# RWKV-7 block with a mixture of experts: y made with its features on the partitions, the head norm taken over partitions, the first gather of x issued in the routing stage

## The diff under test

y is made turned: 64 columns (pq, v or the state) are held and 128 tokens moved, into one bank with features on the partitions. The mean is not subtracted any more; v is turned by a product with a centring matrix instead of the identity, so that y comes out centred. The sum of squares of a head is a product over partitions (`lengths`), the root is taken by GpSimd as before, widened by lnx_g, turned (`turn_scales`) and multiplied in by VectorE (`scale_y`). Bonus and gate are made with features on the partitions too, y is gated straight into yT, and `turn_y` and its copy go. In the last tile these steps stand between the halves of the second output projection and ahead of VectorE's work on the residual. The ring loads now wait for the last gating by GpSimd. x_rows and index live in both stages, t_blocks lies in x_rows, the first gather is issued by GpSimd in the routing stage, and the experts stage splits x after one chunk of weights, not two.

```diff
+    c[:, CST["centre"]] = (s == t) - (s // HD == t // HD) / HD
...
+        x_rows = sb(whole, "x_rows", [P, D])
+        index = sb(whole, "index", [P, 1], I32)
...
-    t_blocks = sb(st, "t_blocks", [P, NT, H, B0])
+    t_blocks = x_rows[:, :].rearrange("p (j h c) -> p j h c", j=NT, h=H)
...
-        sp.wait_ge(sem("y_gated"), NT)
-        sp.dma_start(x_t[:, 1, :], x_rows[1]).then_inc(sem("x_in1"), 16)
-        sp.wait_ge(sem("y_out"), NT)
+        sp.wait_ge(sem("y_gated"), NT + 1)
+        sp.dma_start(x_t[:, 1, :], x_in[1]).then_inc(sem("x_in1"), 16)
...
-            hd = lambda t: t.rearrange("p (h d) -> p h d", h=H)
             wide = lambda t: t.rearrange("p (h o) -> p h o", o=1).broadcast_to([P, H, HD])
-            step = Chain(pool, sem("pool_norm"), j * 5)
-            pool.wait_ge(sem("bonus_read"), j + 2)
-            step(nc.gpsimd.tensor_tensor(y3, y3, rows[:, 1, :], ALU.add))
+            step = Chain(pool, sem("pool_norm"), j * 2)
             pool.wait_ge(sem("lnx_var"), j + 1)
             step(nc.gpsimd.tensor_tensor(rs, var, half[:, 0:H], ALU.pow))
-            step(nc.gpsimd.tensor_tensor(hd(y_b), hd(y_b), wide(rs), ALU.mult))
-            step(nc.gpsimd.tensor_tensor(y_b, y_b, rows[:, 0, :], ALU.mult))
-            step(nc.gpsimd.tensor_tensor(y_b, y_b, y3, ALU.add))
+            nc.gpsimd.tensor_tensor(rs_wide.rearrange("p (h d) -> p h d", h=H), wide(rs),
+                                    lnx_g.rearrange("p (h d) -> p h d", h=H), ALU.mult).then_inc(sem("rs_wide"), 1)
+            pool.wait_ge(sem("rs_wide"), j + 1)
+            pool.wait_ge(sem("bonus_read"), j + 2)
+            b3 = v("lnx_b").rearrange("p (f o) -> p f o", o=1).broadcast_to([P, NF, C])
+            step(nc.gpsimd.tensor_tensor(f(y3), f(y3), b3, ALU.add))
+            pool.wait_ge(sem("y_scaled"), j + 1)
+            pool.sem_inc(sem("wait_only"), 1)
+            nc.gpsimd.tensor_tensor(y_b, y_b, y3, ALU.add).then_inc(sem("y_biased"), 1)
+            pool.wait_ge(sem("y_biased"), j + 1)
             pool.wait_ge(sem("gate_out"), j + 1)
-            nc.gpsimd.tensor_tensor(y_b, y_b, g_sb[:, :], ALU.mult).then_inc(sem("y_gated"), 1)
-            pool.wait_ge(sem("y_gated"), j + 1)
-
-        pool.wait_ge(sem("lnx_in"), 32)
+            pool.sem_inc(sem("wait_only"), 1)
+            nc.gpsimd.tensor_tensor(yT[:, NF:2 * NF, at(j)], f(y_b), f(g_sb[:, :]), ALU.mult).then_inc(sem("y_gated"), 1)
+            pool.wait_ge(sem("y_gated"), j + 2)
...
+        pool.wait_ge(sem("row_tokens"), 1)
+        nc.gpsimd.tensor_copy(index[:, :], tok_of_row[:, 0:1]).then_inc(sem("index"), 1)
+        pool.wait_ge(sem("index"), 1)
+        pool.wait_ge(sem("xn_out"), 16 * (NT + 1))
+        nc.gpsimd.indirect_dma_start(x_rows[:, :], None, xn_dram,
+                                     bass.IndirectOffsetOnAxis(index[:, :], 0)).then_inc(sem("x_rows_in"), 16)
...
+        def lengths(j):
+
+            pe.wait_ge(sem("y_squared"), j + 1)
+            if not isinstance(j, int):
+                pe.wait_ge(sem("turned_out"), j * 4 + 5)
+            for n in range(NF):
+                m = pe.matmul(PS[:, 4, 0:H], f(y2)[:, n, :], cst[:, CST["head"]][:, n * H:(n + 1) * H],
+                              start=(n == 0), stop=(n == NF - 1))
+            m.then_inc(sem("y_sum"), 1)
+
+        def turn_scales(j, bank=1):
+
+            pe.wait_ge(sem("rs_wide"), j + 1)
+            for n in range(NF):
+                m = nc.tensor.transpose(PS[:, bank, n * P:(n + 1) * P], rs_wide[:, n * P:(n + 1) * P], ident)
+            m.then_inc(sem("rs_turned"), 1)
...
-                turn(vT[:, :, 1:1 + C], 4, "v_turned")
+                v_now = vT[:, :, 1:1 + C]
             else:
                 pe.wait_ge(sem("sliced"), before * 3 + 2)
                 pe.wait_ge(sem("state_read"), j)
-                turn(f(v_sl[:, :]), 4, "v_turned")
+                v_now = f(v_sl[:, :])
+
+            for n in range(NF):
+                m = pe.matmul(PS[:, 4, n * P:(n + 1) * P], v_now[:, n, :], cst[:, CST["centre"]],
+                              start=True, stop=True, skip_group_check=True)
+            m.then_inc(sem("v_turned"), 1)
...
+                lengths(before)
...
-                m = pe.matmul(PS[:, 7, 0:H], f(rk_t)[:, n, :], headrk[:, n * H:(n + 1) * H], start=(n == 0), stop=(n == NF - 1))
+                m = pe.matmul(PS[:, 7, n * C:(n + 1) * C], f(half_rk)[:, n, :], f(rk_t)[:, n, :],
+                              start=True, stop=True, skip_group_check=True)
             m.then_inc(sem("bonus"), 1)
             if before is not None:
                 pe.wait_ge(sem("sliced"), before * 3 + 3)
             pe.wait_ge(sem("am_done"), j * H + 7)
-            pe.matmul(PS[:, 6, :], gateT[:, 0:C] if before is None else gsl[:, :], lora_g2[:, :],
-                      start=True, stop=True).then_inc(sem("gate"), 1)
+            for n in range(NF):
+                m = pe.matmul(PS[:, 6, n * C:(n + 1) * C], lora_g2[:, n * P:(n + 1) * P],
+                              gateT[:, 0:C] if before is None else gsl[:, :], start=True, stop=True, skip_group_check=True)
+            m.then_inc(sem("gate"), 1)
...
+                turn_scales(before)
...
-            pe.wait_ge(sem("gate_out"), j + 1)
-            for h in range(H):
-                n, p0, hv = h // 2, HD * (h % 2), slice(h * HD, (h + 1) * HD)
-                yo = y_half(h % 2)[:, n * HD:(n + 1) * HD]
-                pe.matmul(yo, am[:, h, C:2 * C], pq[:, h, HD:2 * HD], start=True, stop=False, skip_group_check=True)
-                pe.matmul(yo, am[:, h, 3 * C:4 * C], vNt[:, hv], start=False, stop=False, skip_group_check=True)
-                m = pe.matmul(yo, f(gT)[p0:p0 + HD, n, :], s0[p0:p0 + HD, n * HD:(n + 1) * HD],
-                              start=False, stop=True, skip_group_check=True)
+            for n in range(NF):
+                for part in range(3):
+                    for q in range(2):
+                        p0, h = HD * q, 2 * n + q
+                        hv = slice(h * HD, (h + 1) * HD)
+                        lhs, rhs = ((pq[:, h, HD:2 * HD], am[:, h, C:2 * C]), (vNt[:, hv], am[:, h, 3 * C:4 * C]),
+                                    (s0[p0:p0 + HD, n * HD:(n + 1) * HD], f(gT)[p0:p0 + HD, n, :]))[part]
+                        m = pe.matmul(PS[p0:p0 + HD, 5, n * C:(n + 1) * C], lhs, rhs, start=(part == 0), stop=(part == 2),
+                                      skip_group_check=True)
             m.then_inc(sem("y"), 1)
-
-        def turn_y(j, bank=1):
-            pe.wait_ge(sem("y_gated"), j + 1)
-            for n in range(NF):
-                m = nc.tensor.transpose(PS[:, bank, n * P:(n + 1) * P], y_b[:, n * P:(n + 1) * P], ident)
-            m.then_inc(sem("y_turned"), 1)
...
-        project_out(1)
-        turn_y(NT - 1, bank=6)
+        project_out(1, (0,))
+        lengths(NT - 1)
+        project_out(1, (1,))
+        pe.wait_ge(sem("gate_out"), NT)
+        turn_scales(NT - 1, bank=6)
...
-            act.wait_ge(sem("gate"), j + 1)
-            nc.scalar.activation(g_sb[:, :], PS[:, 6, :], ACT.Copy).then_inc(sem("gate_out"), 1)
...
+            act.wait_ge(sem("y_gated"), j + 1)
+            act.sem_inc(sem("wait_only"), 1)
+            nc.scalar.activation(g_sb[:, :], PS[:, 6, :], ACT.Copy).then_inc(sem("gate_out"), 1)
             if not last:
                 exps(j + 1)
-            act.wait_ge(sem("y_read"), j + 2)
-            nc.scalar.activation(y2, y_b, ACT.Square).then_inc(sem("y_squared"), 1)
-
-        def y_out(j, bank=1):
-            act.wait_ge(sem("y_turned"), j + 1)
-            nc.scalar.activation(yT[:, NF:2 * NF, at(j)], f(PS[:, bank, :]), ACT.Copy).then_inc(sem("y_out"), 1)
+            act.wait_ge(sem("y"), j + 1)
+            act.sem_inc(sem("wait_only"), 1)
+            nc.scalar.activation(y2, PS[:, 5, :], ACT.Square).then_inc(sem("y_squared"), 1)
+            nc.scalar.activation(y_b, PS[:, 5, :], ACT.Copy).then_inc(sem("y_read"), 1)
...
+        step(nc.vector.tensor_tensor(dT[:, 0, 0:P], ident, cst[:, CST["centre"]], ALU.subtract))
+        for n in range(NF):
+            step(nc.vector.tensor_scalar(f(half_rk)[:, n, :], dT[:, 0, 0:P], float(HD), v("r_k", 1, n), ALU.mult, ALU.mult))
...
-            dve.wait_ge(sem("y"), j + 1)
-            for q in range(2):
-                step(nc.vector.tensor_reduce(halves(mean, 1)[:, q], y_half(q).rearrange("p (n d) -> p n d", n=NF), AX_X, ALU.add))
-            step(nc.vector.tensor_scalar(mean, mean, 1.0 / HD, None, ALU.mult))
-            for q in range(2):
-                ins = nc.vector.tensor_tensor(halves(y_b, HD)[:, q], y_half(q).rearrange("p (n d) -> p n d", n=NF),
-                                              halves(mean, 1)[:, q].broadcast_to([P, NF, HD]), ALU.subtract)
-                step(ins) if q == 0 else ins.then_inc(sem("y_read"), 1)
             if not last:
                 dve.wait_ge(sem("state_read"), j + 1)
+                dve.wait_ge(sem("y"), j + 1)
```

(106 more changed lines are left out.)

10 lines of the change are left out of this document (2 added, 8 removed).

## What the kernel has to compute

```python
hn = rms_norm(x, norm1_g);  z_sgu, p_r, p_k, p_v = split(hn @ w_in)     # 512 tokens, D = 1024
y_a = spatial_gating(gelu(z_sgu), ...)                                   # 8 heads
# RWKV-7, 8 heads of 64: r, k, v, decay, kk, iclr, gate from p_* and hn
def step(state, inp):
    r_t, w_t, k_t, v_t, a_t, b_t = inp
    sa = einsum('bhvk,bhk->bhv', state, a_t)
    state = state * w_t + sa[..., None] * b_t + v_t[..., None] * k_t
    return state, einsum('bhvk,bhk->bhv', state, r_t)
_, y = lax.scan(step, state0, xs)
mu = mean(y, -1);  var = mean(square(y - mu), -1)                        # over the 64 of a head
y = (y - mu) * rsqrt(var + LNX_EPS) * lnx_g + lnx_b
y = y + sum(r * k * r_k, -1, keepdims=True) * v
y_b = y * gate
h = x + concat(y_a, y_b) @ w_out
xn = rms_norm(h, norm2_g);  top 4 of 32 experts from xn @ router_w + router_b
h = h + sum over the 4 of gate * (swiglu(xn @ w1[e] + b1[e]) @ w2[e] + b2[e])
out = rms_norm(h, final_g)
```

## Where the time went without the edit

| | |
|---|---|
| median of 3 runs | 1699.26 us (1698.7 to 1703.94) |
| profiled execution | 1703.41 us, its span 1701.3 us |
| PE, DVE, ACT, POOL busy | 1617.7 us (95%), 1227.4 (72%), 944.3 (56%), 416.2 (24%) |
| RWKV loop and last tile (timeline) | about 246 to 423 us |
| output projections and router | 423 to 493 us |
| routing | 493 to 529 us |
| experts | 529 us to the end |

### Its profile

How to read it: one execution, slowest core, us unless ns; L and a number is a source line. 1 busy time by engine, 2 the same in 40 slices (tenths; PEclk the granted TensorE clock), 3 DMA queues, 4 the chain that set the end, 5 groups by cost and what they waited for, 6 DMA issues and landing times.

```text
span 1701.3 us, 21906 instructions
## 1 busy us (share of the span) xinstructions
PE 1617.7 (95%) x7434; PEld 1249.9 (73%) x7434; DVE 1227.4 (72%) x961; ACT 944.3 (56%) x753; POOL 416.2 (24%) x194
## 2 busy tenths in 40 slices
PE   6998889999976899999999999999999999999997
PEld 3454358887454788888888888888888888888885
DVE  2213764441347789998899988999889988899885
ACT  2113012221104577767777777776777767777674
POOL 1010001220200022342233422234222342223424
PEclk9999998889966999999999999999999999999999
DMA  9001050000603999999999999999999999999995
GB/s 354 0 19 22 16 166 8 0 0 8 235 24 124 364 365 384 380 391 385 386 383 378 393 383 387 383 388 385 382 388 383 383 388 382 390 383 380 392 376 185
DMA packets 105560, 473.15 MB, mean 278 GB/s; under 512 B 18270, under 2 KB 21982, under 8 KB 72703
## 3 DMA queue, kind: packets, MB, share of 16 engines
q1 hardware_dynamic: 94990, 438.58, 65.5%
q0 software_dynamic: 9216, 33.56, 7.4%
q10 hardware_dynamic: 1328, 0.67, 0.2%
HBM read 448.13 MB, written 24.64 MB: 278 GB/s over the span
## 4 chain that ended last, share of the span: by engine, by line
PE 66%; POOL 1%; DMA 1%; DVE 1%; issue 0%; ACT 0%; POOLq 0%; DVEq 0%; ACTq 0%
PE PS L1601 60%; PE PS L1575 3%; PE PS L1594 2%; POOL glu L1556 1%; DMA h_rows<-y_out,index_out 0%; PE PS L1653 0%; DMA x_rows<-xn_rows,index 0%; DVE ring L1803 0%; DVE w_lo L1745 0%; ACT w_hi L1668 0%; DVE ring L1811 0%; POOLq L1467 0%; POOL index_out L1530 0%; POOL stat L1562 0%; DVE hid L1758 0%
## 5 line engine op out<-in xcount | busy, mean ns | idle before, releaser
L1745 DVE TENSOR_TENSOR w_lo<-ring,w_hi 128x2048 fp32r<-128x2048 f32 x384 | 853.9, 2284 | 81.9 <-ACT w_hi L1668 81.9
L1668 ACT ACTIVATE w_hi<-ring 128x2048 fp32r<-128x2048 f32 x384 | 709.9, 1910 | 40.5 <-issue 26.7
L1534 POOL DMA_INDIRECT h_rows<-y_out,index_out x31 | 296.7, 9571 | 408.2 <-ACT y_out L1692 407.3
L1601 PE MATMUL PS<-w_hi,x_hi 128*128 128x512 f32 x1040 | 284.0, 394 | 1.5 <-DVE w_lo L1745 1.5
L1601 PE MATMUL PS<-w_hi,x_lo 128*128 128x512 f32 x1040 | 280.1, 390 | 0.0
L1601 PE MATMUL PS<-w_lo,x_hi 128*128 128x512 f32 x1040 | 279.8, 390 | 0.0
L1601 PEld LDWEIGHTS PS<-w_hi,x_lo 128*128 128x128 f32 x1040 | 195.8, 188 | 41.5
L1601 PEld LDWEIGHTS PS<-w_lo,x_hi 128*128 128x128 f32 x1040 | 195.8, 188 | 41.1
L1601 PEld LDWEIGHTS PS<-w_hi,x_hi 128*128 128x128 f32 x1040 | 194.3, 189 | 41.5 <-DVE w_lo L1745 1.9
L1601 PE MATMUL PS<-w_hi,a_hi 128*128 128x512 f32 x496 | 155.6, 395 | 0.0
L1601 PE MATMUL PS<-w_hi,a_lo 128*128 128x512 f32 x496 | 152.8, 389 | 0.0
(11 more groups left out here) (300 smaller groups left out, 1520.4 us busy)
## 6 DMA issues: line engine op xcount, KB each, us to landing
ring<-in_moe_w SPq DMA_DIRECT2D x384, 1024.0 KB, 7.8
ring<-in_w_in SPq DMA_DIRECT2D x24, 256.0 KB, 9.8
arena<-in_w_in SPq DMA_DIRECT2D x8, 512.0 KB, 13.0
arena<-in_w_out SPq DMA_DIRECT2D x1, 4096.0 KB, 16.5
x_t<-in_x SPq DMA_DIRECT2D x6, 512.0 KB, 6.4
ring<-h_rows SPq DMA_DIRECT2D x4, 512.0 KB, 4.9
out_rows<-ring SPq DMA_DIRECT2D x4, 512.0 KB, 2.6
icT<-in_x SPq DMA_DIRECT2D x2, 512.0 KB, 7.2
```

The lines of the kernel that those rows point to most:

```text
L1534: nc.gpsimd.indirect_dma_start(h_dram, bass.IndirectOffsetOnAxis(index_out[:, :], 0), y_out[:, :], None, compute_op=ALU.add).then_inc(sem( ...
L1601: m = pe.matmul(out[:, q * 512:(q + 1) * 512], x, w[:, q * 512:(q + 1) * 512], start=start and x is hi and w is wh, stop=stop and w is wl, ...
L1668: nc.scalar.activation(w_hi[:, c % RING, :], ring[:, c % RING, :], ACT.Copy).then_inc(sem("high"), 5 if end else 1)
L1745: nc.vector.tensor_tensor(w_lo[:, s, :], ring[:, s, :], w_hi[:, s, :].bitcast(F32), ALU.subtract) \
```

## Measured

New time over old: 0.9824, so faster.

The kernel after takes 1672.09 us (median of 4 runs, 1670.69 to 1674.35) against 1700.49 us before: a ratio of 0.9824, 95% interval 0.9808 to 0.984, 28.4 us less. The profiled execution took 1671.35 us, its span is 1669.2 us.

A forecast was written before the change was run, and what follows sets the result against it. TensorE was taken to bound the RWKV loop. The terms 21 + 7 - 4 - 1 + 5 = 28 us less gave 1671 us, range 1660 to 1684, with 0.94 for faster, 0.04 for within 0.3% and 0.02 for slower.

The forecast's parts named there:

- The main term of the forecast: y stage in the RWKV loop: 24 new products at 2.5 to 4 us, 7 to 8 us a tile less.
- Seven us less in each round and in the last tile, 28 us: RWKV loop on TensorE: 7 us net in each of three rounds, 21 us, and 7 us in the last tile.
- the sums of squares: Work added on TensorE in the RWKV loop: 1.1 us, like the small product beside it.
- centring v: Work added on TensorE in the RWKV loop: an estimated 0.4 us for centring v by a product.
- The rival, a clock that still falls in the loop: Clock falls over the loop's products instead, leaving the kernel at some 1682 us; no separate chance given.
- VectorE's passes for the mean were off the path: RWKV loop: VectorE's passes for the mean did not bound it; no gain counted for them.
- 4 us given back after the last y: After the last y: VectorE waits for the scales, ring loads and tile 2's x start later; 4 us lost.
- 5 us for the gather and the earlier split of x: Start of experts: gather issued before the block boundary, x split one chunk earlier; 5 us less.
- 1 us for the wider bonus matrix early on: Early in the kernel: the wider bonus matrix costs 1 us.

## Afterwards

### Why the prediction was right in its sum and wrong in some of its terms

The kernel went from 1700.5 to 1672.1 us, where 1671 was forecast. The main term of the forecast held by its mechanism. That the sum came out within about 1 us is luck: 4 us were taken for a loss that did not show against the kernel before, and 5 us for a gain that was 1.9 us where it could be seen, and these two errors nearly cancel. The main cause is the form of the products that make y. Put alone into the kernel before, with norm, gating and gather as they were, it gave 1673.0 us against 1703.4 on the same chip, the whole of the gain. (That kernel's y was laid out wrongly for its readers; its instruction counts were those of the kernel before.) The four y stages went from 42.3 to 15.3 us together. At the full clock the old form would have taken 30.4 us, so about 12 of the 27 us are the clock and about 15 the pairing. The form works in these two ways, both on TensorE, which bounds this loop:

- Two heads, held in 64 columns each, run side by side. With the same shapes but the two heads one after the other the kernel took 1689.9 us instead of 1672.8, and y 7.5 us instead of 3.8. From the first y to the end of the last that kernel took 132.6 us, against 117.8 paired and 146.2 before. The Trainium skill, TensorEngine Tiling (Array Packing), section Performance Considerations, advises this swap of the held and the moved side with two column tiles where the moved side is 64 wide; its section Overview gives up to 2x for it, and the trace agrees with 7.5 to 3.8 us.
- The clock stays up. Before, it fell to 1.2 GHz (0.50 to 0.52 of 2.4) between 2.5 and 4.3 us into each of the four y stages, with TensorE busy all the time. The second stage took 10.8 us instead of the 7.6 that its pace at the full clock gives (0.95 us a head, eight heads). After, the clock was 1.00 through the whole round, and it was 1.00 too with 7.5 us of unpaired y. So the form and not the length of the stage decides; what in the form does it stays open. The Trainium skill, TensorE: Matmul & The Clock Gate, section What's actually happening, says that the gate follows how busy the engine has been. By the busy time of the trace it was fully busy when the clock fell, so that rule alone does not foretell the fall, and the measurement decides.

Point by point:

- Seven us less in each round and in the last tile, 28 us: right in the sum. First y to end of last y went from 146.2 to 117.8 us, 28.4 less. The parts are uneven: 6.8 us in each of the first two rounds (41.7 to 34.9), 8.8 in the third, 6.1 in the last y stage, as the old clock fell at different places in the stages and came back at different places behind them. The terms hold: y 3.8 us where 2.5 to 4 was estimated, 0.96 us for the sums of squares where 1.1 was taken, 0.5 us more for centring v where 0.4 was estimated (1.16 us with the centring against 0.66 without it, both at the full clock), and the clock stayed up. The rival, a clock that still falls in the loop, did not come.
- VectorE's passes for the mean were off the path: right for the kernel before, and nearly so with the fast y. With the fast y and the old norm TensorE waits 1.11 us for the first mask products instead of 0.51 us, but that round, 34.1 us, is still shorter than the 34.9 of the whole change. Moving the norm costs TensorE more than it frees: some 0.9 us for the squares (their 0.96 us overlap the next piece a little) and 0.5 for the centring against 0.6 of the wait, which is the 0.8 us between the two rounds. In the time of the kernels this is not resolved: with the gather as before, the kernel with the whole new norm took 1676.2 us and the one with the new y alone 1673.0, and the intervals of the two overlap.
- 4 us given back after the last y: wrong. This step put the cost of the new order against an unchanged clock. The order does cost: VectorE waits for the scales, the first residual comes 16.7 us after the last y (7.7 with the new y alone) and TensorE waits 6.71 us, and the stretch to the logits is 69.3 us against 67.2 with the new y alone, 2.1 us. But the kernel before began its second projection at the low clock that the old y left behind (16.28 us, 14.0 with the new y), so against it nothing was lost, 69.7 to 69.3. The x of tile 2 comes late too, its residual 42.5 us after the last y against 36.9 with the new y alone; 3.5 us of that come back, as the third and fourth projections are no longer broken by a wait of about 4 us and run at a higher clock behind it (0.90 over the stretch to the logits, against 0.81 and 0.69).
- 5 us for the gather and the earlier split of x: too much. With both put back as they were, it took 15.2 us from VectorE's last addition of the routing stage to the experts' first product, and 13.3 us in the kernel after: 1.9 us. The step took the boundary between the stages as fixed. The gather is in flight with the last stores of h, which took 4.3 us to land instead of 2.7, and SyncE, which waits for them before the boundary, waited 5.2 us instead of 2.5. The experts stage began 7.9 us after the last addition instead of 5.1, so 2.8 us of what the gather gave were lost. What the stage boundary would cost with an early gather and no stores beside it was not tried. The whole kernel took 1676.2 us with the two put back and 1672.8 without, 3.4 more, but the runs of the two overlap. The 1.5 us that the boundary does not explain lie mostly in the experts' first block: from its first product to that of the next block it took 29.6 us, with TensorE busy for 26.4, against 28.7 and 25.5 for as many pieces. They do not go with the gather: that stretch took 29.8 us in the kernel with the heads one after the other, which gathers early, and 28.4 in the kernel before, which gathers late.
- 1 us for the wider bonus matrix early on: not resolved. The first y began at 276.9 us before and at 277.7 after, 0.8 us later. But the kernel with the new y alone, which is the kernel before up to that place, began it at 279.3 us, and the kernel after with the heads one after the other, which is the kernel after up to there, at 280.4. The stretch varies by more than the term.
- Not foreseen: the routing stage is 1.5 us shorter, 31.5 us at a mean clock of 0.61 instead of 33.0 at 0.55 in the same work (its table product took 5.67 us instead of 6.85). The code after the change is not enough to bring it: the kernel with the heads one after the other has the same routing code and took 33.0 us at 0.55 again. So it goes with the granted clock; what sets that clock there was not tried.

### What to carry to other kernels

Where a product moves only 64 columns against 128 held, look at its mirror: hold the 64, move the 128, and put two such products on different halves of the columns right behind each other. Here the mirror without the pairing, with the moved norm, brought 13.6 us of the loop's 28.4, and the pairing the other 14.8. At the full clock the mirror alone is no faster (7.5 us against 7.6), so what it brought is the clock. Then look at the granted clock of the stretch, not only at the busy share: 3.2 of one old stage's 10.8 us were the clock, and the low clock ran on into the next stage. Before a difference of 1 or 2 us in some stage is put down to a change, compare that stage in kernels whose code is the same there: here such stretches differed by up to 2.7 us. A transfer issued early must be checked against what else has to land before the next barrier; here it cost 2.8 us of what it saved.

### What the runs showed of the hardware

- In each of the four y stages with 128 columns held and 64 moved the granted clock fell to 0.50 to 0.52 while TensorE was busy all the time (in the first, 3.80 of 3.80 us before the fall and 6.90 of 6.90 us from there on). With 64 held and 128 moved it stayed at 1.00 over 7.50 of 7.50 us. A full busy share in the profile did not mean here that the clock stays up.
- Pieces on different column halves overlap fully: the four pieces of two heads' products took 0.39 to 0.44 us when the heads were in turn, and the two pieces of one head's product 0.38 to 0.43 us when they were not.
- Two 512 KB stores with one indirect gather in flight beside them landed in 4.3 us instead of 2.7 us.
- Stretches of the same code differed between executions with the clock granted in them: the routing stage took 31.5 us at a mean of 0.61 and 33.0 us at 0.55.
